# Causal attention in three float32r passes, with turns and values in one visit each

## The edit

Each causal product becomes three float32r products, high by high, high by low and low by high. For this ScalarE makes high parts and VectorE low parts of q and k (during K0, K1 and V0), of each half of v (after piece 2 of V1 and of GA0, in the loop ahead of that visit's normalising) and of the turned probabilities (after piece 4). In all three jobs both pairs of heads are now turned after piece 4, and both are weighed after piece 6.

```diff
+QK_SPLITS = {(K0, 2): Q0, (K0, 4): Q1, (K1, 4): K0, (V0, 6): K1}
+V_SPLITS = {(V1, 2): V0, (GA0, 2): V1}
...
+        def qk_parts(g):
+            own = slice(0, NF) if g in (Q0, K0) else slice(NF, 2 * NF)
+            return (a[:, own] for a in ((qT, q_hi, q_lo) if g in (Q0, Q1) else (kT, k_hi, k_lo)))
+
+        def v_columns(g):
+            return slice(0, COLS) if g == V0 else slice(COLS, 2 * COLS)
...
@@ scores
+                        pe.wait_ge(qk_split, len(QK_SPLITS))
                         head = NF * CAUSAL_JOBS[g] + f
-                        pe.matmul(ps[:, b, 0:P], qT[:, head, 0:P], kT[:, head, 0:P], start=True, stop=True)
-                        m = pe.matmul(ps[:, b, P:P + S], qT[:, head, P:S], kT[:, head, :], start=True, stop=True)
+                        for acc, tok, keys in ((ps[:, b, 0:P], slice(0, P), slice(0, P)),
+                                               (ps[:, b, P:P + S], slice(P, S), slice(0, S))):
+                            pe.matmul(acc, q_hi[:, head, tok], k_hi[:, head, keys], start=True, stop=False)
+                            pe.matmul(acc, q_hi[:, head, tok], k_lo[:, head, keys], start=False, stop=False)
+                            m = pe.matmul(acc, q_lo[:, head, tok], k_hi[:, head, keys], start=False, stop=True)
@@ weigh_values
-                        c = (NF * CAUSAL_JOBS[g] + f) * HD
-                        pe.matmul(ps[:, b, 0:S], v[:, 0, c:c + HD], probsT[:, f, 0:S], start=True, stop=False)
-                        m = pe.matmul(ps[:, b, P:S], v[:, 1, c:c + HD], probsT[:, f, S:S + P],
-                                      start=False, stop=True)
+                        pe.wait_ge(v_split, CAUSAL_JOBS[g] + 1)
+                        pe.wait_ge(probsT_split, 2 * CAUSAL_JOBS[g] + pair + 1)
+                        c = slice((NF * CAUSAL_JOBS[g] + f) * HD, (NF * CAUSAL_JOBS[g] + f + 1) * HD)
+                        acc = ps[:, b, 0:S]
+                        pe.matmul(acc, v_hi[:, 0, c], probsT_hi[:, f, 0:S], start=True, stop=False)
+                        pe.matmul(acc, v_hi[:, 0, c], probsT_lo[:, f, 0:S], start=False, stop=False)
+                        pe.matmul(acc, v_lo[:, 0, c], probsT_hi[:, f, 0:S], start=False, stop=False)
+                        acc = ps[:, b, P:S]
+                        pe.matmul(acc, v_hi[:, 1, c], probsT_hi[:, f, S:S + P], start=False, stop=False)
+                        pe.matmul(acc, v_hi[:, 1, c], probsT_lo[:, f, S:S + P], start=False, stop=False)
+                        m = pe.matmul(acc, v_lo[:, 1, c], probsT_hi[:, f, S:S + P], start=False, stop=True)
@@ TensorE's loop, for a job's group
                     if a == 4:
                         turn_probs(g, 0)
-                    if a == 5:
                         turn_probs(g, 1)
+                    if a == 6:
                         weigh_values(g, 0)
-                    if a == 6:
                         weigh_values(g, 1)
@@ ScalarE's loop
+                if (g, a) in QK_SPLITS:
+                    whole, hi, _ = qk_parts(QK_SPLITS[g, a])
+                    act.wait_ge(evacuated, QK_SPLITS[g, a] + 1)
+                    act.activation(hi, whole, ACT.Copy).then_inc(qk_hi_done, 1)
+                if (g, a) in V_SPLITS:
+                    own = v_columns(V_SPLITS[g, a])
+                    act.wait_ge(evacuated, V_SPLITS[g, a] + 1)
+                    act.activation(v_hi[:, :, own], v[:, :, own], ACT.Copy).then_inc(v_hi_done, 1)
                 if g in JOBS:
...
                     if a == 4:
                         copy_probsT(g, 0)
-                    if a == 5:
                         copy_probsT(g, 1)
+                    if a == 6:
                         copy_att(g, 0)
-                    if a == 6:
                         copy_att(g, 1)
@@ VectorE
+            def turned_lo(g, pair):
+
+                dve.wait_ge(probsT_ready, 2 * JOBS.index(g) + pair + 1)
+                own = slice(2 * pair, 2 * pair + 2)
+                b = bank0(g + 1) + 2 * pair
+                dve.tensor_tensor(probsT_lo[:, own, 0:S + P], ps[:, b:b + 2, 0:S + P],
+                                  probsT_hi[:, own, 0:S + P].bitcast(F32), ALU.subtract).then_inc(probsT_split, 1)
...
+                if (g, a) in QK_SPLITS:
+                    k = list(QK_SPLITS).index((g, a))
+                    whole, hi, lo = qk_parts(QK_SPLITS[g, a])
+                    dve.wait_ge(qk_hi_done, k + 1)
+                    dve.tensor_tensor(lo, whole, hi.bitcast(F32), ALU.subtract).then_inc(qk_split, 1)
+                if (g, a) in V_SPLITS:
+                    own = v_columns(V_SPLITS[g, a])
+                    dve.wait_ge(v_hi_done, list(V_SPLITS).index((g, a)) + 1)
+                    dve.tensor_tensor(v_lo[:, :, own], v[:, :, own], v_hi[:, :, own].bitcast(F32), ALU.subtract
+                                      ).then_inc(v_split, 1)
+                if g in CAUSAL_JOBS and a == 4:
+                    turned_lo(g, 0)
+                    turned_lo(g, 1)
                 if g in JOBS:
```

More of the change, by code:

```diff
@@ L92, in build @@
         early.close()
+        early = ExitStack()
+        q_hi = sb("q_hi", [P, 2 * NF, S], F32R, early)
+        k_hi = sb("k_hi", [P, 2 * NF, S], F32R, early)
+        v_hi = sb("v_hi", [P, TH, 2 * COLS], F32R, early)
+        probsT_lo = sb("probsT_lo", [P, NF, 2 * S], F32R, early)
+        early.close()
         yT = sb("yT", [P, KT, 2, S], F32R)
@@ L102, in build @@
         early.close()
+        early = ExitStack()
+        q_lo = sb("q_lo", [P, 2 * NF, S], F32R, early)
+        k_lo = sb("k_lo", [P, 2 * NF, S], F32R, early)
+        early.close()
         x_res = sb("x_res", [P, TH, D])
@@ L106, in build @@
         early.close()
-        v = sb("v", [P, TH, 2 * COLS])
+        early = ExitStack()
+        v = sb("v", [P, TH, 2 * COLS], F32, early)
+        early.close()
+        v_lo = sb("v_lo", [P, TH, 2 * COLS], F32R)
         fg = sb("fg", [P, D])
@@ L115, in build @@
         probs = sb("probs", [P, NF, 2 * S], F32, early)
-        probsT = sb("probsT", [P, NF, 2 * S], F32, early)
+        probsT_hi = sb("probsT_hi", [P, NF, 2 * S], F32R, early)
         early.close()
@@ L194, in build @@
         probsT_ready = sem("probsT_ready")
+        qk_hi_done = sem("qk_hi_done")
+        qk_split = sem("qk_split")
+        v_hi_done = sem("v_hi_done")
+        v_split = sem("v_split")
+        probsT_split = sem("probsT_split")
         pv_done = sem("pv_done")
@@ L605, in copy_probsT @@
                 b = bank0(g + 1) + 2 * pair
-                dst = probs_end[:, NF + 2 * pair:NF + 2 * pair + 2] if g == MEM_JOB else probsT[:, 2 * pair:2 * pair + 2]
+                dst = probs_end[:, NF + 2 * pair:NF + 2 * pair + 2] if g == MEM_JOB else probsT_hi[:, 2 * pair:2 * pair + 2]
                 act.activation(dst[:, :, 0:w], ps[:, b:b + 2, 0:w], ACT.Copy).then_inc(probsT_ready, 1)
```

## The computation

```python
h = rmsnorm(x, norm_g)
z = h @ w_in
q_a, k_a, v_a, g_a, u_p, g_p, q_m, g_m = jnp.split(z, IN_OFFSETS, axis=-1)
...
# moba_attention: 8 heads of 128
s_own = jnp.einsum('bhqd,bhkd->bhqk', qc, k_own).astype(jnp.float32) * scale
s_own = jnp.where(kpos[None, :] <= qpos[:, None], s_own, -jnp.inf)
p = jax.nn.softmax(s_own, axis=-1).astype(v.dtype)
return jnp.einsum('bhqk,bhkd->bhqd', p, v_own)
...
y_a = y_a.reshape(B, S, MOBA_WIDTH) * jax.nn.silu(g_a)
y_p = multiscale_pool(u_p, w_pool, pool_scale) * jax.nn.silu(g_p)
mem_h = rmsnorm(mem, mem_norm_g)
mk, mv = jnp.split(mem_h @ w_mem_kv, 2, axis=-1)
y_m = memory_attention(q_m, mk, mv)          # 4 heads over 256 memory tokens
y_m = y_m.reshape(B, S, MEM_WIDTH) * jax.nn.silu(g_m)
y = jnp.concatenate([y_a, y_p, y_m], axis=-1) @ w_out
return rmsnorm(x + y, final_norm_g)
```

## Baseline

| | |
|---|---|
| time, median of three | 439.49 us |
| profiled execution's own time | 439.04 us |
| its span | 437.1 us |
| granted TensorE clock, mean | 0.996 |
| PE busy | 428.5 us (98%) |
| DVE busy | 266.5 us (61%) |
| ACT busy | 220.1 us (50%) |
| L733 DVE, low part of a piece, 128x1024, x137 | mean 1282 ns |
| L551 ACT, high part of a piece, 128x1024, x137 | mean 1058 ns |
| L432 and L433, causal scores | 128 and 256 columns, x16 each |
| L464 and L465, causal values | 256 and 128 columns, x16 each |
| L448, causal turns | 128 columns, x24 |

### One profiled run, no edit

How to read it: one execution, slowest core, us unless ns; L and a number is a source line. 1 busy time by engine, 2 the same in 40 slices (tenths; PEclk the granted TensorE clock), 3 DMA queues, 4 the chain that set the end, 5 groups by cost and what they waited for, 6 DMA issues and landing times.

```text
span 437.1 us, 6026 instructions
## 1 busy us (share of the span) xinstructions
PE 428.5 (98%) x2260; PEld 368.2 (84%) x2260; DVE 266.5 (61%) x294; ACT 220.1 (50%) x300; POOL 26.5 (6%) x48
## 2 busy tenths in 40 slices
PE   9999999999999999999999999999999999999993
PEld 8888888888888888888888888888888888888882
DVE  4865865545464676746466677848664574648622
ACT  6854684744443435636544544454464545357311
POOL 1000000000000020000020200001000201121200
PEclk9999999999999999999999999999999999999998
DMA  8999959665555554543629865445635256655022
GB/s 287 405 402 411 390 198 372 190 186 186 187 186 193 190 160 174 183 134 106 204 97 328 346 196 192 161 175 190 211 127 193 82 180 221 211 173 194 0 96 98
DMA packets 25370, 89.78 MB, mean 205 GB/s; under 512 B 2944, under 2 KB 3200, under 8 KB 24448
## 3 DMA queue, kind: packets, MB, share of 16 engines
q1 hardware_dynamic: 23760, 81.16, 54.5%
q10 hardware_dynamic: 1584, 8.26, 4.8%
HBM read 87.31 MB, written 2.10 MB: 205 GB/s over the span
## 4 chain that ended last, share of the span: by engine, by line
PE 92%; issue 3%; DMA 2%; SPq 1%; DVE 1%; ACT 0%; DVEq 0%; POOLq 0%; POOL 0%; ACTq 0%
PE ps L384 36%; PE ps L387 18%; PE ps L400 11%; PE ps L401 11%; PE ps L402 11%; DMA w_raw<-in_w_mem_kv 2%; PE ps L433 1%; PE ps L464 1%; PE ps L460 1%; PE ps L428 1%; PE ps L448 1%; PE ps L465 0%; PE ps L432 0%; PE ps L444 0%; PE ps L534 0%
## 5 line engine op out<-in xcount | busy, mean ns | idle before, releaser
L733 DVE TENSOR_TENSOR w_lo<-w_raw,w_hi 128x1024 fp32r<-128x1024 f32 x137 | 173.9, 1282 | 119.1 <-ACT w_hi L551 118.9
L551 ACT ACTIVATE w_hi<-w_raw 128x1024 fp32r<-128x1024 f32 x137 | 143.5, 1058 | 129.9 <-PE ps L387 74.8
L384 PE MATMUL ps<-xT,w_hi 128*128 128x512 f32 x640 | 202.3, 397 | 0.0
L387 PEld LDWEIGHTS ps<-xT,w_lo 128*128 128x128 f32 x640 | 120.2, 188 | 28.4
L387 PE MATMUL ps<-xT,w_lo 128*128 128x256 f32 x640 | 125.8, 278 | 0.0
L384 PEld LDWEIGHTS ps<-xT,w_hi 128*128 128x128 f32 x640 | 98.0, 189 | 0.4
L400 PE MATMUL ps<-w_hi,yT 128*128 128x512 f32 x110 | 42.8, 389 | 0.0
L401 PE MATMUL ps<-w_lo,yT 128*128 128x512 f32 x110 | 42.8, 389 | 0.0
L402 PE MATMUL ps<-w_hi,yT 128*128 128x512 f32 x110 | 42.8, 389 | 0.0
L400 PE MATMUL ps<-w_hi,xT 128*128 128x512 f32 x64 | 25.5, 398 | 0.0
L402 PE MATMUL ps<-w_hi,xT 128*128 128x512 f32 x64 | 25.0, 390 | 0.0
(11 more groups left out here) (137 smaller groups left out, 387.7 us busy)
## 6 DMA issues: line engine op xcount, KB each, us to landing
w_raw<-in_w_in SPq DMA_DIRECT2D x96, 512.0 KB, 4.3
w_raw<-in_w_out SPq DMA_DIRECT2D x32, 512.0 KB, 4.2
w_raw<-in_w_mem_kv SPq DMA_DIRECT2D x13, 512.0 KB, 12.8
x_t_raw<-in_x_t SPq DMA_DIRECT2D x8, 256.0 KB, 13.4
rows<-in_x ACTq DMA_DIRECT2D x2, 1024.0 KB, 10.4
rows<-in_mem ACTq DMA_DIRECT2D x2, 1024.0 KB, 9.2
x_res<-in_x ACTq DMA_DIRECT2D x2, 1024.0 KB, 8.9
mem_raw<-in_mem_head SPq DMA_DIRECT2D x3, 512.0 KB, 7.8
```

Of the source, the lines that this page charges most:

```text
L384: pe.matmul(ps[:, bank0(g) + f, :], hi[:, t, f * P:(f + 1) * P], moving[:, kt], start=(kt == 0), stop=(kt == KT - 1), skip_group_check=True)
L387: m = pe.matmul(ps[:, bank0(g) + f, 0:S], lo[:, t, f * P:(f + 1) * P], moving[:, kt, 0], start=False, stop=(kt == KT - 1), skip_group_chec ...
L551: act.activation(halves_of(n)[0], w_raw[:, n % RAW], ACT.Copy).then_inc(hi_done, 1)
L733: dve.tensor_tensor(lo, w_raw[:, n % RAW], hi.bitcast(F32), ALU.subtract).then_inc(lo_done, 1)
```

## Measured

New time over old: 1.0058, so slower.

The changed kernel takes 441.76 us (median of 6 runs, 441.38 to 442.00), and the kernel before, timed beside it, 439.18 us. The ratio is 1.0058, 95% interval 1.0048 to 1.0069: 2.6 us slower. The prediction was 444.5 us, 440.0 to 446.0.

The account below looks back on a forecast made before the run. TensorE, busy 98%, was taken as the bound, so only its products and waits count. Four visits at 1.5 us with no wait, near 5.5 us, gave 445.0 us in the likeliest case; the forecast was 444.5 us, 440.0 to 446.0.

Parts of the forecast that it names:

- What bounds the kernel: TensorE over the whole span: busy 98%, waiting for nothing during the jobs, so each microsecond of products or waits moves the end.
- The price of a 128-column float32r matmul: Scores and values on TensorE: likeliest 0.22 us each, a pair 1.02 us, 1.5 us more per four-head visit; chance about 0.55.
- The wait itself: TensorE's turns after piece 4: second pair normalised late, costing 1.1 us in V1 and about 0.9 in GA0.
- the likeliest case: Four visits on TensorE at 1.5 us more, wait hidden under slower scores: near 5.5 us, 445.0 us; chance about 0.55.
- The case named for 0.11 us a matmul: Scores and values with 128 columns at 0.11 us: products change nearly nothing, the waits alone remain, 441.5 us; no chance given.
- Merging gains nothing: Memory and causal jobs on TensorE: a merged visit gains nothing, as plain visits show no switching gap.
- The rest of the new work was free: Other new VectorE work, beyond the low part of v: meets buffers four pieces deep and costs nothing.

## Afterwards

### Why the direction was right and the size was wrong

**The main cause of the 2.6 us is that TensorE waits for VectorE's normalising of the second pair of heads.** The change turns that pair straight behind the first, and puts the low part of v (1.14 us of VectorE) ahead of its normalising. In the changed kernel's trace the wait is 0.98 us in V1 and 0.72 us in GA0. With the low part of v moved behind the normalising and nothing else changed, the kernel took 439.72 us in place of 441.76. With plain products, merging alone gave 439.20 us, the parts of v alone 439.15 us, and both together 441.17 us, beside 439.2 for the kernel before. With merging and the parts of v, but plain products, the stretch from V1's first score to GM's first score grew by 2.06 us (148.29 to 150.35); the three-pass products made it 150.62.

- **What bounds the kernel: right.** TensorE was said to be the limit all the way, so that only its products and its waits count. Its busy time stayed (428.6 against 428.5 us), and the new waits came out at the end nearly one for one: 1.98 us of waits beside plain products made the stretch from V1's first score to GM's 2.06 us longer.
- **The price of a 128-column float32r matmul: wrong, and this is the step that failed.** The prediction held it likeliest that a narrow float32r matmul loses its rate and costs as much as a whole plain float32 product, 0.22 us, which made 1.5 us more a visit and 5.5 us over four. (Four visits at 1.5 us are 6.0; the sum had slipped.) It measured 0.115 us, the average of 128 and 256 columns. Four heads' scores take 2.75 us against 2.62 before, 0.13 us more a visit. With the low part of v moved, so that no wait was left, the four visits together cost 0.51 us (148.29 to 148.80 us on the stretch from V1's first score to GM's), where 5.5 had been summed. Nothing in the trace had pointed to the loss of rate; it only had no row that ruled it out.
- **Why three passes save nothing here.** Each matmul comes with a weight load, and in these visits the loads start about 0.115 us apart (0.10 to 0.13 in the rows). Three passes for two products are six loads a head, 0.69 us. With every score matmul at 256 columns the visit went from 2.75 only to 2.83 us, and with successive passes sent to two banks it stayed at 2.75 us. So width and accumulation into one bank are ruled out as the limit of the narrow ones. The loads are the likeliest limit: they come evenly, while a matmul can start 0.05 us behind a narrow one. That is read from the rows and not shown by a run, as none changed the loads; a limit on issuing each pair of load and matmul would look the same. The Trainium skill's page "TensorE: Matmul & The Clock Gate", section "LDWEIGHTS (loading the stationary operand)", puts a load at its columns over 1.2 in ns, an estimate of 107 ns for 128 columns, and the spacing here comes near it (about 0.115 us). The same page of the Trainium skill, in its section "Back-to-back issue gap", states some 81 ns for a pair of load and 128-column matmul; in float32r it measured 0.115 us here, in a mix of 128 and 256 columns, and that decides.
- **The wait itself: right in place and cause, a little large.** It was put at 1.1 us in V1 and 0.9 in GA0, and came to 0.98 and 0.72; where the products stay plain, as those numbers had assumed, it measured 1.10 and 0.88. But the likeliest case had hidden it under slower scores, "with no wait", and so left out of its sum the term that proved to be the largest. The hiding itself is real: the 0.13 us by which the scores are later took 0.12 us off the first wait and 0.16 off the second.
- **The case named for 0.11 us a matmul was the true one.** It summed to 441.5 us, by the waits alone, from 439.49 us for the kernel before. It put the products at "nearly nothing", though by its own numbers three passes at 0.11 and three at 0.12 us are 0.69 us a pair against 0.65, 0.6 us over sixteen pairs; they measured 0.51, of which the waits hid about half. The error lay in which case was held likeliest. That case reached "slower" by a cost that is not there, so its direction was luck: 5.0 us of loss were forecast, from products, and 2.6 came, from the wait.
- **Merging gains nothing: right.** The merged visits alone gave a ratio of 0.9998 (0.9989 to 1.0008). The rest of the new work was free, as said: VectorE is busy 10.3 us more (276.8 - 266.5) and ScalarE 6.0 us more (226.1 - 220.1), and TensorE has no new wait in the jobs but the two.

### What to carry to other kernels

When steps of a pipelined job are moved closer together, look first at what the gap between them was hiding: the second turn stood a piece of weights, 2.7 us, behind the first, and an op of 1.14 us in each of two jobs that was free with this slack cost 1.9 us without it. An op with no early reader belongs behind the one whose reader waits. And count a small float32r product by its matmuls, each with its weight load, and not by its columns: at 128 columns three passes cost more than a plain float32 product (three at about 0.115 against 0.22 us), while at 256 columns they are cheaper (three at 0.118 against 0.43 us).

### What the runs showed of the hardware

- A float32r matmul of 128 columns costs nearly as much as one of 256: 0.115 us on average in a mix of both, 0.118 us for 256 alone. The starts in the records are uneven (0.05 to 0.06 us behind the first narrow one of a head, 0.17 behind the first wide one), and only the mean over a head, 0.69 us for six, is a price.
- Going from float32r to plain float32 matmuls and back has no price that can be read: with plain products and one visit in plain float32 fewer in each job the kernel took 439.20 us against 439.25, and the stretch from V1's first score to GM's 148.29 us in both.
- The stretch up to about 18 us varies by 0.6 us between executions whose code there is the same: a group of weight matmuls starts at 18.04 us in the changed kernel and at 17.45 us in the one whose low part of v was moved, and V1's first score at 166.21 and 165.62. That is why terms under half a microsecond were read between V1's first score and GM's.
